# Input x in four pieces, swapped slot roles, and two operand splits moved, in a two-layer fp32 trunk

**Profile.** The page is one execution under the profiler, slowest core; times in us unless marked ns, Lnnn a source line. Parts: engine busy times, 40 slices in busy tenths (PEclk is TensorE's granted clock), DMA queues, the critical chain, the costliest instruction groups (busy, mean ns, idle before and its releaser), DMA issues.

```text
span 1362.7 us, 18574 instructions
## 1 busy us (share of the span) xinstructions
PE 1337.4 (98%) x6806; PEld 1135.3 (83%) x6806; DVE 1092.1 (80%) x879; ACT 928.7 (68%) x833; POOL 62.3 (5%) x73
## 2 busy tenths in 40 slices
PE   7999999999999999999999999999999999999997
PEld 6789999979878888888888888888888888888886
DVE  5555555677469889888988988898898889889897
ACT  7554444465557778777777877877777777777775
POOL 1000100000121000000000000000000000000000
PEclk9999999999889999999999999999999999999999
DMA  9337755543349999999999999999999999999993
GB/s 371 108 124 254 246 188 186 185 155 124 132 162 379 395 397 369 391 387 352 396 373 395 364 387 385 363 396 387 373 368 388 387 355 398 376 392 367 394 395 120
DMA packets 193514, 431.33 MB, mean 317 GB/s; under 512 B 7104, under 2 KB 36928, under 8 KB 193344
## 3 DMA queue, kind: packets, MB, share of 16 engines
q1 hardware_dynamic: 189552, 416.60, 83.2%
q0 software_dynamic: 3632, 13.11, 2.4%
q10 hardware_dynamic: 288, 1.05, 0.2%
HBM read 422.34 MB, written 8.39 MB: 316 GB/s over the span
## 4 chain that ended last, share of the span: by engine, by line
PE 96%; DVE 3%; ACT 1%; DMA 0%; issue 0%; DVEq 0%; ACTq 0%
PE bank L1026 15%; PE bank L1033 15%; PE bank L1029 15%; PE bank L1057 7%; PE bank L1062 7%; PE bank L1067 7%; PE bank L701 4%; PE bank L707 4%; PE bank L704 4%; PE bank L723 2%; PE bank L729 2%; PE bank L717 2%; PE bank L1075 2%; DVE dw_lo L1406 1%; PE bank L793 1%; PE bank L686 1%
## 5 line engine op out<-in xcount | busy, mean ns | idle before, releaser
L1772 DVE TENSOR_TENSOR wlo<-raw,whi 128x2048 fp32r<-128x2048 f32 x286 | 653.0, 2291 | 84.6 <-ACT whi L1342 83.0
L1342 ACT ACTIVATE whi<-raw 128x2048 fp32r<-128x2048 f32 x286 | 548.1, 1919 | 137.6 <-PE bank L1033 73.1
L1026 PE MATMUL bank<-whi,xe_hi 128*128 128x512 f32 x896 | 244.7, 395 | 0.0
L1033 PE MATMUL bank<-whi,xe_lo 128*128 128x512 f32 x896 | 240.1, 390 | 0.0
L1029 PE MATMUL bank<-wlo,xe_hi 128*128 128x512 f32 x896 | 239.8, 389 | 0.0
L1029 PEld LDWEIGHTS bank<-wlo,xe_hi 128*128 128x128 f32 x896 | 168.2, 188 | 35.7
L1033 PEld LDWEIGHTS bank<-whi,xe_lo 128*128 128x128 f32 x896 | 168.2, 188 | 35.4
L1026 PEld LDWEIGHTS bank<-whi,xe_hi 128*128 128x128 f32 x896 | 164.6, 188 | 31.7
L1057 PE MATMUL bank<-whi,ht_hi 128*128 128x512 f32 x444 | 121.1, 394 | 0.0
L1062 PE MATMUL bank<-wlo,ht_hi 128*128 128x512 f32 x444 | 118.8, 389 | 0.0
L1067 PE MATMUL bank<-whi,ht_lo 128*128 128x512 f32 x444 | 118.8, 389 | 0.0
(11 more groups left out here) (327 smaller groups left out, 1279.5 us busy)
## 6 DMA issues: line engine op xcount, KB each, us to landing
raw<-in_od_moe_w_up SPq DMA_DIRECT2D x104, 1024.0 KB, 8.1
raw<-in_od_moe_w_down SPq DMA_DIRECT2D x96, 1024.0 KB, 7.5
raw<-in_od_moe_w_gate SPq DMA_DIRECT2D x88, 1024.0 KB, 7.7
raw_more<-in_od_moe_w_gate SPq DMA_DIRECT2D x24, 1024.0 KB, 7.5
raw_more<-in_od_moe_w_down SPq DMA_DIRECT2D x16, 1024.0 KB, 8.3
raw<-in_ev_ffn_w_gate SPq DMA_DIRECT2D x11, 1024.0 KB, 5.3
raw<-in_ev_ffn_w_up SPq DMA_DIRECT2D x11, 1024.0 KB, 5.6
raw<-in_ev_ffn_w_down SPq DMA_DIRECT2D x11, 1024.0 KB, 4.9
```

Of the source, the lines that this page charges most:

```text
L1026: mm(bank[:, :], xe_hi[:, 4 * half + k, :], hi[:, k * 512:(k + 1) * 512], start=half + k == 0, stop=False)
L1033: last = mm(bank[:, :], xe_lo[:, 4 * half + k, :], hi[:, k * 512:(k + 1) * 512], start=False, stop=4 * half + k == KD - 1)
L1342: A(whi[:, n % SPLIT, :], raw_of(U_DENSE + n), ACT.Copy).then_inc(hi_ready, 1)
L1772: V.tensor_tensor(wlo[:, n % SPLIT, :], raw_of(U_DENSE + n), whi[:, n % SPLIT, :].bitcast(F32), ALU.subtract).then_inc(lo_ready, 1)
```

**Old kernel.**

| | us |
|---|---|
| median of three runs (1361.17, 1361.18, 1364.66) | 1361.18 |
| profiled execution, device time | 1364.55 |
| its span | 1362.7 |
| TensorE busy in the span (98%) | 1337.4 |
| share of TensorE in the chain that ended last | 96% |
| TensorE busy in the 100 us from 600 to 700 (experts) | 100.00 |
| start of the first matmuls of the pooling projection, after the latent one | 20.31 |
| granted TensorE clock, 0 to 60 us / 345 to 360 / 360 to 370 / 390 to 400 / 600 to 700 | 1.00 / 0.93 / 0.77 / 0.59 / 1.00 |

**Computes.**

```python
def reference(x, ...):
    # even layer
    h = rms_norm(x, ev_norm_mix)
    x = x + even_mixer(h, ...)            # h @ w_in, pooling | latent attention, @ w_out
    h = rms_norm(x, ev_norm_ffn)
    x = x + swiglu(h, w_gate, w_up, w_down)
    # odd layer
    h = rms_norm(x, od_norm_mix)
    x = x + odd_mixer(h, ...)             # h @ w_in, attention | u * spatial gate, @ w_out
    h = rms_norm(x, od_norm_ffn)
    x = x + moe_swiglu(h, router, w_gate, w_up, w_down)   # top 2 of 8
    return rms_norm(x, final_norm)
```

**Change tried.** The four pieces: x is loaded as four pieces of 128 tokens by 512 features, the first feature halves first; transposes, gains and splits follow in that order, with the splits of units 0 and 1 between them (`TURNED` numbers the transposes). From the last output unit of the even mixer on, ring slots 0 and 1 swap their roles. The third odd unit (`U_ODD0 + 2`) is split ahead of the gelu's table load. The low half of `U_ODD0 + 9` is made after the first masked scores and maxima.

```diff
-    out = [0, 1, HOME_M, 0, 1] + [0, 1, HOME_E, 1]
+    out = [0, 1, HOME_M, 0, 1] + [0, 1, HOME_E, 0]
     for i in range(U_ODD0 + 8 - U_EVEN):
-        out.append((0, HOME_E if i < 6 else HOME_M, 1)[i % 3])
-    return out + [1, 0, 1, 0, HOME_O, 1]
+        out.append((1, HOME_E if i < 6 else HOME_M, 0)[i % 3])
+    return out + [0, 1, 0, 1, HOME_O, 0]
...
+def TURNED(layer, c, b):
+
+    return (TC * b + c if layer == 0 else 2 * c + b) + 2 * TC * layer
...
-            transpose_x(0, 0, 0)
-            transpose_x(0, 0, 1)
-            transpose_x(0, 1, 0)
-            transpose_x(0, 1, 1)
+            for b in range(2):
+                for c in range(TC):
+                    transpose_x(0, c, b)
...
-            def norm(layer, gain, ahead, func):
+            def norm(layer, gain, ahead, func, third):
 
                 gained(layer, gain, 0)
                 split_to(ahead)
...
                 root(layer)
+                split_to(third)
                 load_table(func)
...
-            for c in range(TC):
-                act.dma_start(x[:, c, :], x_dram[:, c, :]).then_inc(x_in[c], 16)
+            for b in range(2):
+                for c in range(TC):
+                    act.dma_start(x[:, c, b * 512:(b + 1) * 512], x_dram[:, c, b * 512:(b + 1) * 512]).then_inc(x_in[c][b], 16)
             load_table(ACT.Sqrt)
             act.wait_ge(gains_in, 16)
-            gained(0, "g_mix0", 0)
-            split_to(0)
-            gained(0, "g_mix0", 1)
+            for c in range(TC):
+                gained(0, "g_mix0", c, (0,))
+                split_to(c)
+            for c in range(TC):
+                gained(0, "g_mix0", c, (1,))
             split_to(2)
...
-            norm(2, "g_mix1", U_ODD0 + 1, ACT.Gelu_apprx_tanh)
+            norm(2, "g_mix1", U_ODD0 + 1, ACT.Gelu_apprx_tanh, U_ODD0 + 2)
...
             low_halves(0, "g_mix0", 0, 0)
-            low_halves(0, "g_mix0", 0, 1)
             split_to(0)
             low_halves(0, "g_mix0", 1, 0)
+            split_to(1)
+            low_halves(0, "g_mix0", 0, 1)
             low_halves(0, "g_mix0", 1, 1)
             split_to(2)
...
-            split_to(U_ODD0 + 9)
             dve.wait_ge(mixed_done, 1)
...
             for c in range(TC):
                 masked_scores(1, c, score_scale[:, c:c + 1], biased)
                 maxima(1, c)
+                split_to(U_ODD0 + 9)
```

More of the change, by code:

```diff
@@ L358, in build @@
         gains_in = sem("gains_in")
-        x_in = [sem(f"x_in{c}") for c in range(TC)]
+        x_in = [[sem(f"x_in{c}_{b}") for b in range(2)] for c in range(TC)]
         bias_in = sem("bias_in")
@@ L658, in transpose_x @@
                 else:
-                    pe.wait_ge(x_in[c], 16)
+                    pe.wait_ge(x_in[c][b], 16)
                 for k in range(4 * b, 4 * b + 4):
@@ L677, in tokens_major @@
                     for c in range(TC):
-                        out, cols, done = banks[c][:, 0:width], slice(c * P, (c + 1) * P), TC * KD * layer + KD * c + k0
+                        out, cols = banks[c][:, 0:width], slice(c * P, (c + 1) * P)
                         for k in range(nk):
-                            pe.wait_ge(hT_act, done + k + 1)
+                            pe.wait_ge(hT_act, 4 * TURNED(layer, c, (k0 + k) // 4) + (k0 + k) % 4 + 1)
                             mm(out, hT_hi[:, k0 + k, cols], w_hi[:, k, :], start=k0 + k == 0, stop=False)
@@ L689, in tokens_major @@
                         for k in range(nk):
-                            pe.wait_ge(hT_dve, done + k + 1)
+                            pe.wait_ge(hT_dve, 4 * TURNED(layer, c, (k0 + k) // 4) + (k0 + k) % 4 + 1)
                             last = mm(out, hT_lo[:, k0 + k, cols], w_hi[:, k, :], start=False, stop=k0 + k == KD - 1)
@@ L1141, in load_table, with gained @@
                 chain(A(warm[:, 1:2], warm[:, 0:1], func))
-            def gained(layer, gain, c):
-                for b in range(2):
-                    act.wait_ge(xT_done, 2 * (TC * layer + c) + b + 1)
+            def gained(layer, gain, c, halves=(0, 1)):
+                for b in halves:
+                    act.wait_ge(xT_done, TURNED(layer, c, b) + 1)
                     for k in range(4 * b, 4 * b + 4):
@@ L1150, in square @@
             def square(layer, c):
-                act.wait_ge(*((x_ready, 4 * (layer - 1) + 2 * c + 2) if layer else (x_in[c], 16)))
+                if layer:
+                    act.wait_ge(x_ready, 4 * (layer - 1) + 2 * c + 2)
+                else:
+                    act.wait_ge(x_in[c][0], 16)
+                    act.wait_ge(x_in[c][1], 16)
                 A(xn[:, c, :], x[:, c, :], ACT.Square, scale=D ** -0.5, accum_out=ms[:, layer, c, 0:1]).then_inc(msq_done, 1)
@@ L1255, in _ @@
             split_to(U_EVEN)
-            norm(1, "g_ffn0", U_EVEN + 1, ACT.Silu)
+            norm(1, "g_ffn0", U_EVEN + 1, ACT.Silu, U_EVEN + 1)
             for step in range(FFS):
@@ L1418, in low_halves @@
             def low_halves(layer, gain, c, b):
+                dve.wait_ge(hT_act, 4 * TURNED(layer, c, b) + 4)
                 for k in range(4 * b, 4 * b + 4):
-                    if k % 4 == 0:
-                        dve.wait_ge(hT_act, TC * KD * layer + KD * c + k + 4)
                     V.scalar_tensor_tensor(hT_lo[:, k, c * P:(c + 1) * P], turned(layer, c, k), PR(gain)[:, k:k + 1],
```

**Effect.** About level: a run takes 0.24% less time than it did.

| | before | after |
|---|---|---|
| median, nine executions each, us | 1361.24 | 1358.52 |
| range, us | 1361.12 to 1364.88 | 1358.17 to 1361.62 |
| ratio after to before, 95% interval | | 0.9976, 0.9967 to 0.9985 |
| profiled execution: device time / span, us | 1364.55 / 1362.7 | 1361.39 / 1359.5 |

The executions of both kernels lie in two groups about 3 us apart, the upper ones, as far as they were profiled, with one stretch at half clock more (in the profiled one after, 0.50 granted from 70 to 75 us and 0.83 from 75 to 80, so some 6.7 us), and single times are therefore compared within the lower group: 1361.12 to 1361.24 before, 1358.17 to 1358.80 after, by their medians 2.7 us apart. The change is faster by 0.24%, within the forecast range.

A forecast was written before the change was run, and what follows sets the result against it. The prediction took TensorE to bound the kernel (1337.4 of 1362.7 us busy) and summed the idle time removed: 2.6 us of waits plus 1.1 at the start, 1361.18 - 3.7 = 1357.5 us, range 1355.7 to 1361.0.

The forecast's parts named there:

- the whole gain of the dense part moves the experts forward: Dense part to expert part: TensorE bounds both, so what the dense part gains moves the whole expert part forward.
- The three waits: Dense part: waits of 0.8 us (mixer's end), 1.1 (third odd unit) and 0.7 (second scores) go, 2.6 in all.
- the low half of the first u unit would come just in time: Second scores: u low half, moved behind the first maxima, should come just as the unit's low matmuls want it.
- The start: Start: first x piece lands 0.5 us sooner, first matmuls over 1 us sooner; about 1.1 us remains at the pooling projection.
- nearly unbroken up to there: Start: ScalarE nearly unbroken up to the third unit's split, ending at 13.71; that shifts only with the landing of x.
- The sum: Whole kernel: 2.6 us from the waits and 1.1 from the start make 3.7; 1361.18 - 3.7 = 1357.5.
- The clock around the routing: Routing: TensorE's clock, granted 0.59 from 390 to 400 us, falls 20 us longer, costing 8.2 us: 1365.7; slower had chance 0.06.

**Why the prediction was right in the total and wrong in one term.**

The main cause of the measured 2.7 us is that TensorE no longer stands still at three places in the dense part; read from the matmul ahead of each stall to the one after it, 1.06, 1.40 and 0.94 us went, 3.4 in all. The three edits behind them, without the x pieces, took 1357.86 us, 3.6 below the kernel before; the x pieces without them, compared in the same way, took 1361.36 us beside 1361.42. The three edits were not timed one by one, but each stalled matmul waited for the operand or the sum whose making one edit moved. That the whole gain of the dense part moves the experts forward, as forecast, holds: TensorE's busy time hardly changed (1337.4 to 1337.7 us) and the span fell by 3.2.

**The three waits, forecast at 2.6 us: the mechanism right, the size too low.** The forecast added the waits as listed, 0.8, 1.1 and 0.7. Each stall cost 0.24 to 0.30 us more (1.06, 1.40 and 0.94), at the first two because the overlap with the group ahead went too and the group behind was slower. At the third odd unit it took 3.21 us from the start of the four matmuls ahead of the stall to the start of the next group but one with the wait of 1.10, and 1.81 without it. The remark that the low half of the first u unit would come just in time held, with nothing to spare: made after the first maxima it ran from 336.45 to 338.73, the matmuls that use it are placed from 338.47 on, and no wait is listed.

**The start, forecast at 1.1 us: wrong, it gave nothing.** This is the step that failed: that half-size pieces land sooner, the first by some 0.5 us, that the first unit's matmuls begin over a microsecond sooner, that TensorE then catches up with ScalarE's split of the third unit and waits there, and that 1.1 us is left of it at the pooling projection. The first piece did land sooner, and by more than forecast: TensorE began at 4.11 instead of 5.21. But the third and the fourth piece are issued when weight units are being issued too, and TensorE waited for them until 7.43 and 9.10, while before all sixteen transposes ran on from 5.21 without a wait. All sixteen stand ahead of the projection in TensorE's order, so it began at 9.87 instead of 9.43.

ScalarE, forecast as nearly unbroken up to there, stood still twice for weight units (0.50 and 0.63 us), and its split of the third unit began at 12.31 instead of 12.01. TensorE did not wait there: from 9.87 to 25.71 no wait of it is listed, though its first matmuls were slow (0.90 us for a pair that took 0.54 from 12 us on). Of the pooling projection's start 0.43 us was left (19.88 for 20.31). That went at 25.71, where TensorE waited for the latent rows scaled by their norm. VectorE makes these behind the low halves of two pooling units, and those began 0.25 us later than before (18.32 for 18.07), after ScalarE's late splits. So TensorE began there only 0.06 sooner than before, and the query projection 0.02 sooner (32.12 for 32.14).

This is one execution of each kernel. In two others with x in four pieces and transposed in the same order, one of them of the whole change, the pooling projection began at 20.90 and 21.53, and the query projection at 32.69 and 33.33, so later than in the trace before.

The Trainium skill, in Trainium Kernel Development and Optimization, section Key Constraints, says that transfers issued from SyncE, ScalarE and GpSimd run on the same 16 DMA engines and interleave. The trace agrees: with x on ScalarE's queue and the weights on SyncE's, the quickest of the four pieces took 3.3 us from issue to landing and the slowest 6.9, where the two before took 4.4 and 5.4.

The loads as a whole fell behind: 321 GB/s from 6 to 8 us against 399 before. The sixth weight unit was split at 26.85 behind its landing, against 26.05 before; but it belongs to the output projection, and TensorE waited for nothing between 25.71 and 32.12, so that cost nothing here. The Trainium skill, in DMA: Bandwidth & Descriptors, section Specifications, gives 512 B as the smallest transfer at full rate. That would clear the pieces' 2 KB runs, and the trace agrees: x in two transfers with runs of 2 KB moved 394 GB/s in the same window.

With x back in two whole pieces but the new order of halves kept, the kernel took 1357.41 us beside 1358.23 for the change on the same chip, and its query projection began at 31.71. The one with whole pieces was 4.0 us below the kernel before, the three edits alone 3.6 on another chip. So the new order may give some 0.4 us, and the four pieces take it back and perhaps more.

**The sum.** 2.6 + 1.1 = 3.7 was forecast; 3.4 + 0 less what the pieces cost was there, and 2.7 (nine executions) and 3.2 (five more) were measured. The total came near by luck: one term was too low and the other too high.

**The clock around the routing.** A clock that falls for longer there was the forecast's way to a slower kernel. It did not come: from 380 to 400 us the granted clock was 0.80 before and 0.74 after, but from 380 to 410, with all of the dip in both, 0.83 before and after.

**What to carry to other kernels.**

Where one engine bounds a kernel, as here, start from its list of waits, but measure each from the instruction ahead of the stall to the one after it, for here each stall cost about a quarter of a microsecond more than the wait that is listed. A load cut into pieces is as late as its last piece for a consumer that takes all pieces in order, and a piece that is issued among other loads can land late, as here. Before moving a start forward, look for the next thing that the same chain waits for, here VectorE's work on the latent rows, some 20 us later.

**What the runs showed of the hardware that was not expected.**

- With gaps at the start TensorE's matmuls stayed slow for longer. In the change, where the transposes came in three bursts, a pair of its 416-column matmuls took 0.90 us at 10.71 and 0.54 at 12.37; in the run of the pieces alone, with the same bursts, 0.90 still at 12.67. Before, with one burst, a pair took 0.71 at 9.43 and 0.54 from 11.31 on. In the run of the three edits alone a pair took 0.90 from 12 to 14 us, where 0.50 was granted, so that is the pace of the lower of the two levels of 1.2 and 2.4 GHz. But the granted clock listed for the change is 1.00 in every window from 4 to 28 us: only the durations show its slow start.
- A stretch at half clock falls at another place in another execution, and in some there is none. The change's profiled run was granted 0.50 from 70 to 75 us and 0.83 from 75 to 80, where the kernel before was at 1.00; the kernel before had 0.78 and 0.54 from 355 to 365, where the change was at 1.00; the change run again, at 1359.12 us, had 1.00 in all windows up to 380. A trace that is compared line by line must first be cleared of these.
- With x in four pieces the DMA moved 321, 294, 283 and 282 GB/s from 6 to 8 us in four traces, and with two transfers 394 to 402 in four. Why four transfers slow the loads beside them was not tried and stays open.
